# Two modulation blocks moved from the scan stage to the first norm of the second layer

## The edit

The batch that is computed in the weave of the scans loses its last two blocks: `MODS[18:20]` become the late pair of layer 0 (they stand in the set-up of its experts), and the pair that stood there, `MODS[20:22]`, is computed around the first norm of layer 1, one block before the two products of the norm and one behind them. This pair is a batch of its own. Its `adt` step (copy of the bank to `ada` on DVE, four transposes on PE, reduction on DVE) stands behind the third step of layer 1, that is behind `odd qc 0`, `sums qc 0`, `rope qc 0`, and ahead of `odd qc 1`; `shift_logits` of layer 1 follows it. The two blocks head the ring's stream of layer 1. With two fillers fewer, `scans_with` spreads the rest anew.

```diff
-    *scans_with(project("fb") + MODS[11:14] + project("g") + MODS[14:20] + out_half(0, 1)[:5]),
+    *scans_with(project("fb") + MODS[11:14] + project("g") + MODS[14:18] + out_half(0, 1)[:5]),
...
-LATE_MODS = [MODS[20:22], MODS[22:]]
-BATCHES = [MODS[0:4], MODS[4:10], MODS[10:20], *LATE_MODS]
+LATE_MODS = [MODS[18:20], MODS[22:]]
+NORM_MODS = MODS[20:22]
+BATCHES = [MODS[0:4], MODS[4:10], MODS[10:18], LATE_MODS[0], NORM_MODS, LATE_MODS[1]]
+PAIRS = [*LATE_MODS, NORM_MODS]
...
-STEPS1 = [("shift_logits", 1), *first_projections(), *attention(), *out_half(1, 1)]
+FIRST = first_projections()
+STEPS1 = [*NORM_MODS, *FIRST[:3], ("adt", BATCHES.index(NORM_MODS)), ("shift_logits", 1), *FIRST[3:], *attention(), *out_half(1, 1)]
...
+                elif kind == "adt":
+                    full(dve, *ada_group(NORM_MODS[0]))
+                    V.tensor_copy(ada[:, u % 2, :], bank(*ada_group(NORM_MODS[0]))[:, :]).then_inc(free_of(*ada_group(NORM_MODS[0])), 1)
+                    turned(u)
...
+            modulation(*NORM_MODS[0][1:])
             norm1(1)
+            modulation(*NORM_MODS[1][1:])
             for step in STEPS1:
                 kind, u = step[0], step[-1]
-                if kind == "odd":
+                if kind == "adt":
+                    turn_modulation(u)
+                elif kind == "odd":
```

More of the change, by code:

```diff
@@ L103 @@
     *project("ff"), MODS[10],
-    *scans_with(project("fb") + MODS[11:14] + project("g") + MODS[14:20] + out_half(0, 1)[:5]),
+    *scans_with(project("fb") + MODS[11:14] + project("g") + MODS[14:18] + out_half(0, 1)[:5]),
     ("shift_logits", 0), *out_half(0, 1)[5:7], ("scale_heads", UNITS[-1][1]), out_half(0, 1)[7], ("shift_sum", 0), *out_half(0, 0),
 ]
-LATE_MODS = [MODS[20:22], MODS[22:]]
-BATCHES = [MODS[0:4], MODS[4:10], MODS[10:20], *LATE_MODS]
+LATE_MODS = [MODS[18:20], MODS[22:]]
+NORM_MODS = MODS[20:22]
+BATCHES = [MODS[0:4], MODS[4:10], MODS[10:18], LATE_MODS[0], NORM_MODS, LATE_MODS[1]]
 BATCH_OF = {step: (n, place) for n, batch in enumerate(BATCHES) for place, step in enumerate(batch)}
+PAIRS = [*LATE_MODS, NORM_MODS]
 MOST = max(map(len, BATCHES))
 def ada_group(step):
-    late = [batch for batch in LATE_MODS if step in batch]
-    return ("ada", *(late[0][0] if late else step)[1:])
+    pair = [batch for batch in PAIRS if step in batch]
+    return ("ada", *(pair[0][0] if pair else step)[1:])
 COND_AT = 2 * (MOST - 1)
@@ L271, in groups_of @@
     if kind == "mod":
-        return [("ada", *step[1:])]
+        return [ada_group(step)] if ada_group(step) == ("ada", *step[1:]) else []
     if kind in ("decays", "products", "outputs"):
@@ L1754, in modulation @@
                 n, place = BATCH_OF[step]
-                late = BATCHES[n] in LATE_MODS
-                opens, closes = not late or place == 0, not late or step == BATCHES[n][-1]
+                paired = BATCHES[n] in PAIRS
+                opens, closes = not paired or place == 0, not paired or step == BATCHES[n][-1]
                 w = loaded(index[step])
```

## The computation

```python
def adaln(cvec, w, b):
    m = jax.nn.silu(cvec) @ w + b                 # w_mod[l]: 1024 x 6144
    m = m.reshape(cvec.shape[:-1] + (1, 6, D_MODEL))
    return [m[..., i, :] for i in range(6)]
...
    m_ctx = adaln(c_ctx, w_mod[l], b_mod[l])
    m_lat = adaln(c, w_mod[l], b_mod[l])
```

## The kernel as it stood

| | before |
|---|---|
| median of 3 runs | 1168.26 us (1166.31 to 1168.76) |
| the profiled execution | 1167.51 us, span 1165.7 us |
| PE busy | 1091.6 us, 94% of the span |
| DVE busy | 395.4 us, 34% |
| ACT busy | 222.5 us, 19% |
| DMA | 326.21 MB, mean 280 GB/s |
| chain that ended last | PE 80%, DMA 8%, DVE 4%, SPq 4%, ACT 2% |

### Its profile

The page is one execution under the profiler, slowest core; times in us unless marked ns, Lnnn a source line. Parts: engine busy times, 40 slices in busy tenths (PEclk is TensorE's granted clock), DMA queues, the critical chain, the costliest instruction groups (busy, mean ns, idle before and its releaser), DMA issues.

```text
span 1165.7 us, 13395 instructions
## 1 busy us (share of the span) xinstructions
PE 1091.6 (94%) x5030; PEld 522.8 (45%) x5030; DVE 395.4 (34%) x965; ACT 222.5 (19%) x499; POOL 93.4 (8%) x160
## 2 busy tenths in 40 slices
PE   5999999999999899989999989999998999799998
PEld 1455545446456633333333434455655433243334
DVE  5323243443654611111111365553745311111113
ACT  2311200433124100000000232234444000000001
POOL 0000201000100101010010110000000010001020
PEclk9999999999999899999999999999999999899999
DMA  9843837351838939999969723222039999999974
GB/s 368 343 180 144 325 117 297 144 227 72 353 162 335 423 135 425 424 424 426 424 267 423 309 110 116 110 82 82 1 117 422 424 425 425 424 426 425 420 288 150
DMA packets 46950, 326.21 MB, mean 280 GB/s; under 512 B 7693, under 2 KB 9101, under 8 KB 16688
## 3 DMA queue, kind: packets, MB, share of 16 engines
q1 hardware_dynamic: 36000, 295.95, 61.8%
q0 software_dynamic: 10896, 29.52, 6.7%
HBM read 312.97 MB, written 22.28 MB: 288 GB/s over the span
## 4 chain that ended last, share of the span: by engine, by line
PE 80%; DMA 8%; DVE 4%; SPq 4%; ACT 2%; issue 1%; DVEq 0%; ACTq 0%
PE bank L1934 20%; PE bank L1853 14%; PE bank L1952 11%; PE bank L1845 9%; PE bank L2148 7%; DMA arena<-in_moe 5%; DMA ring<-in_proj 3%; SPq L637 2%; SPq L634 2%; PE bank L1763 2%; PE bank L1879 1%; PE bank L1888 1%; PE bank L2070 1%; PE bank L2115 1%; PE bank L2002 1%
## 5 line engine op out<-in xcount | busy, mean ns | idle before, releaser
L1934 PE MATMUL bank<-arena,cT 128*64 128x512 f32 x880 | 237.4, 593 | 2.7 <-DVE arena L1452 1.5
L1853 PE MATMUL bank<-ring,hT 128*128 128x512 f32 x384 | 170.1, 598 | 4.1 <-ACT hT L813 3.0
L1934 PE MATMUL bank<-ring,cT 128*64 128x512 f32 x464 | 151.4, 614 | 7.9 <-DMA ring<-in_moe 5.8
L1934 PEld LDWEIGHTS bank<-arena,cT 128*64 128x64 f32 x880 | 77.1, 137 | 120.1 <-issue 120.0
L1952 PE MATMUL bank<-arena,hT 128*64 128x512 f32 x512 | 113.4, 595 | 13.6 <-ACT hT L884 8.9
L1853 PEld LDWEIGHTS bank<-ring,hT 128*128 128x128 f32 x384 | 72.3, 192 | 90.5 <-issue 86.8
L1503 DVE TENSOR_TENSOR hT<-bank,hT 128x512 f32<-128x512 f32 x21 | 14.5, 692 | 285.3 <-PE bank L1934 285.3
L1845 PE MATMUL bank<-hT,ring 128*128 128x384 f32 x320 | 104.8, 487 | 0.0
L2148 PE MATMUL bank<-cT,ring 128*128 128x384 f32 x256 | 85.4, 490 | 0.6 <-DMA ring<-in_proj 0.6
L1934 PEld LDWEIGHTS bank<-ring,cT 128*64 128x64 f32 x464 | 48.5, 141 | 82.0 <-issue 82.0
L1845 PEld LDWEIGHTS bank<-hT,ring 128*128 128x128 f32 x320 | 60.5, 190 | 44.7 <-issue 4.1
(11 more groups left out here) (313 smaller groups left out, 1098.2 us busy)
## 6 DMA issues: line engine op xcount, KB each, us to landing
arena<-in_moe SPq DMA_DIRECT2D x132, 1024.0 KB, 19.5
ring<-in_proj SPq DMA_DIRECT2D x41, 2048.0 KB, 10.7
ring<-in_moe SPq DMA_DIRECT2D x60, 1024.0 KB, 17.9
y_rows<-cT POOLq DMA_DIRECT2D x12, 512.0 KB, 8.0
arena<-y_rows POOLq DMA_DIRECT2D x12, 512.0 KB, 6.4
h_rows<-hT POOLq DMA_DIRECT2D x6, 512.0 KB, 12.4
arena<-in_hyconst SPq DMA_DIRECT2D x1, 1792.0 KB, 11.8
xT<-in_x SPq DMA_DIRECT2D x1, 1536.0 KB, 8.1
```

The lines of the kernel that those rows point to most:

```text
L1853: ins = mm(ps[:, :], src[:, k, P * i : P * i + P], w[:, k, :], start=k == 0, stop=k == KD - 1)
L1934: ins = mm(psum[kind][rows, :], mo["hS"][:, k, rows], w[side].rearrange("p (k n) -> p k n", k=KD)[:, k, :], start=k == 0, stop=k == KD - 1)
```

## Timing with the edit

New time over old: 1.0091, so slower.

| | before | after |
|---|---|---|
| median | 1167.28 us (4 runs) | 1178.72 us (4 runs, 1176.35 to 1180.02) |
| ratio, after to before | | 1.0091, 95% interval 1.0073 to 1.0109 |
| profiled execution, span | 1165.7 us | 1176.4 us |

The changed kernel is 0.9% slower. The forecast was 1170.4 us, with a range that ended at 1173.5 us.

A forecast was written before the change was run, and what follows sets the result against it. PE was taken to set the pace (busy 94%, 80% of the chain of waits). 1168.3 - 2.8 (weave) + 5.5 (stall at layer 1's norm) = 1171.0 us, put slightly lower at 1170.4 us, range 1166.5 to 1173.5 us.

The forecast's parts named there:

- The direction: Whole kernel: chances of slower 0.44, within 0.2% 0.42, faster 0.14.
- The sum: Weave and norm of layer 1: 1168.3 - 2.8 + 5.5 = 1171.0 us, with no term for other places.
- The stall ahead of the transposes: Norm of layer 1: PE stands still about 4.8 us until DVE copies the bank; with 0.66 us of transposes, 5.5 us lost.
- nothing behind it would give the time back: Behind the four transposes of layer 1: nothing gives the 5.5 us back.
- The gain in the weave: Weave of the scans: 6.0 us at most, less 3.2 us that opens, gives 2.8 us gained.
- two waits for the ring: Weave, beside the two removed blocks: waits of 1.48 and 0.65 us go, part of the 6.0 us.
- 1.9 us that would open behind the fifth `products`: Weave: about 5.2 us from `products` to `outputs`, only 3.3 us of fillers, so some 1.9 us left open.
- 1.3 us ahead of the transposes of the heads: Weave: one output tile instead of two ahead of transposes that waited 1.44 us on DVE, so about 1.3 us more opens.
- The gap at the norm: Norm of layer 1: idle times of 2.61 and 2.99 us each hold a block of 1.92 us, so the two cost nothing.

## Looking back

### Why the prediction was wrong

The changed kernel took 1178.72 us, 0.9% more than before; 1170.4 us had been forecast. The direction was held likelier than the other way, but a cost of 6 us was not seen at all, and another was put too low.

- **The main miss: the numbers of the PSUM banks.** The sum had two places, the weave and the norm of layer 1, and took for granted that nothing else changes. But banks are handed out in turn, and two blocks fewer move every later tile by two banks. In the set-up of the experts of layer 0 the late pair of modulation blocks takes bank 0 by name; it came to stand behind a tile of context rows that VectorE frees only after the routing. PE waited 4.77 us there, where it had not waited before, and ran at a lower granted clock behind the wait (0.70, the pair in 5.18 instead of 3.64 us). With the old bank numbers put back the changed kernel took 1172.67 us; with the new numbers alone, and no block moved, the kernel before went from 1167.19 to 1173.73 us. That is about 6 us, and it is shown from both sides. The diff shows the fewer blocks, and the rotation is in the kernel's text: it could have been read.
- **The stall ahead of the transposes: right in kind, too small.** Forecast were 4.8 us of standing still and 0.66 us of transposes, 5.5 us. The wait measured 5.07 us, from the copy on VectorE that stands behind the sums and the norm of the first tile, as argued. What the sum left out is that TensorE's clock was low behind it (0.54 over 4.5 us): four transposes took 1.08 us, the next two tiles 15.53 instead of 13.90 us. With the copy moved ahead on VectorE, and nothing else, the changed kernel took 1171.83 us: the stall cost 6.9 us. The forecast that nothing behind it would give the time back held: the changed kernel was 9.3 us late behind the stall and 9.0 us late at the first product of the experts of layer 1.
- **The gain in the weave: right in sum, by luck.** Forecast were 2.8 us: 6.0 us for two blocks and two waits for the ring, less 1.9 us that would open behind the fifth `products` stage of the scans, with one block and an output tile of 1.4 us left there, and 1.3 us ahead of the transposes of the heads. The weave gained 2.7 us, but not by these terms. Behind the fifth `products` the changed kernel still has two blocks and an output tile, and such a tile takes 2.7 us; nothing there waits for VectorE. Instead that tile waits 2.01 us for its weights and then runs at a granted clock of 0.63, 4.42 us in all, and the transposes wait 2.03 instead of 1.44 us. Errors of either sign cancelled.
- **The gap at the norm: better than free.** The two moved blocks were said to cost nothing there. They left 0.90 and 1.14 us of 2.61 and 2.99 us idle, and gave some 1.7 us back in the tile behind. In the kernel before, the gap was followed by 4.5 us at a granted clock of 0.62; filled with the blocks, the first projection tile ran at 1.00. With useless products in the same gaps the kernel before went from 1167.17 to 1163.96 us, and its first three projection tiles from 22.53 to 20.86 us; the rest of that gain is not shown to come from the gaps.
- **What stays open.** With the moved blocks, the experts' loads run at about 420 GB/s in the full slices, without them at 425, in every trace taken, and the experts of both layers take some 2.5 us longer, a third cost that the sum did not have. Other bank numbers, the other order of the ring's slots, and added instructions on PE do not change the rate. Only the loads of 1 MB into one of the two buffers that take them, `arena`, are slower (2.49 instead of 2.44 to 2.45 us from landing to landing; into the other, the ring, 2.50 to 2.51 us in both). A buffer declared ahead of `arena` is 128 bytes per partition shorter with the moved blocks; that this moves `arena` and costs the 1% was not tested.

Together, 6.0 + 6.9 + 2.5 us lost, 2.7 us gained in the weave and 1.7 us behind the gap, make 11.0 us, an estimate from these traces and runs; the medians differ by 11.4 us, the profiled executions by 10.7 us.

With both repairs, the old bank numbers and the early copy, the move is worth it: 1164.73 us, ratio to before 0.9978 (0.9969 to 0.9987).

### What to carry to other kernels

When a step is taken out of a static program that hands out buffers in turn, every later step gets another buffer: look for steps that take a buffer by name, and at who frees that buffer last. A wait of TensorE is to be priced with the slow stretch behind it: here waits of 4.8 and 5.1 us cost 6 and 6.9 us. And a consumer that is placed early in TensorE's order needs its producer as early in the other engine's order, not at the same step of a common list.

### What the runs showed of the hardware that had not been expected

Idle times of 2 to 3 us already cost clock. In the kernel before, PE was idle for 2.61 us and, 1.7 us of work later, for 2.99 us; the granted clock was 1.00 between the two and 0.62 over the 4.5 us behind them. With 0.89 and 1.27 us idle in their place it was 1.00, and the kernel with useless products in the gap was 0.3% faster than the one without. In the changed kernel a wait of 2.01 us in the weave was followed by 0.63 over 4.4 us. It does not happen every time: behind the same wait of 1.90 us in attention the same 37 matrix instructions took 9.90 us at a mean of 0.83 in the kernel before and 8.24 us at 1.00 in the changed one. The Trainium skill, "TensorE: Matmul & The Clock Gate", Part 1, says that the throttled state is the default and that activity releases it. These rows agree in so far as activity that nothing uses kept the clock up.

The rate of the saturated loads differed by 1% between two sets of kernels that load the same bytes (about 420 and 425 GB/s), steadily from trace to trace, and only in the loads into one of the two buffers (2.49 against 2.44 to 2.45 us from landing to landing of 1 MB).
